# Two transformer stacks in one launch: activation buffers flattened, with an offset of their own per stage, and the first modulation computed on TensorE

## The chip, the cores and the metric

The kernel runs on one core of a Trainium2 chip, as one launch. The metric is the device time in microseconds (us); smaller is better. TensorE (PE) multiplies matrices, VectorE (DVE) and ScalarE (ACT) work elementwise, GpSimd (POOL) issues some transfers and adds a few tiles, SyncE (SP) issues the large weight transfers. SBUF is the on-chip memory of 128 partitions, PSUM holds the matmul results in 8 banks.

## The reference, cut to what matters

Two blocks of two layers each run one after the other on 256 tokens of 1024 features. The first block also carries 256 context tokens, so most of its matmuls have 512 columns; the rest of the program has 256. A layer is a feed-forward part, a mixer and a feed-forward part, each behind an RMS norm:

```python
def _pre(h, gain, shift, scale):
    return _rmsnorm(h, gain) * (1.0 + scale) + shift

def _swiglu(h, w_gate, w_up, w_down):
    return (jax.nn.silu(h @ w_gate) * (h @ w_up)) @ w_down

mx = (silu_c @ ada_w[i] + ada_b[i]).reshape(B, N_MOD, 1, D)    # nine shifts, scales and gates
fx = _swiglu(_pre(hx, norm_w[i, 0], mx[:, 0], mx[:, 1]), ...)  # first feed-forward part
hx = hx + 0.5 * mx[:, 2] * fx
```

All of this is float32. The modulation (`mx` for the tokens, `mc` for the context) is a matrix-vector product with a 1024 x 9216 matrix per layer of the first block. The very first norm needs its first two parts, shift and scale; the third, the gate, is needed only after the first feed-forward part. The second block has plain norms and no modulation. Its mixers are retention with dilated attention, and gated linear attention; those of the first block are grouped-query and differential attention.

## The kernel before

Activations lie transposed: features on the partitions, tokens along the columns. A product in float32 accuracy is made of three matmuls in the fast float32 format: activations and weights are each split into a high and a low part, and `three` (lines 726 to 728) adds high x high, low x high and high x low. The moving operand of these matmuls is an activation buffer: `XH`/`XL` for whatever a norm or a mixer hands on, `HH`/`HL` for the hidden features of a feed-forward part. The stationary operand is a 128 x 128 block of `WH` or `WL`, which PE loads ahead of each matmul (`LDWEIGHTS`, the profile's PEld). SP loads each weight tile into `raw`; ACT writes its high part (`high`, line 1225) and DVE the rest (`low`, line 1559) into four slots of `WH`/`WL`.

The work is a list of such products (`Gemm`). Kind "up" is gate and up projection of a feed-forward part, "res" a down or output projection that adds to the residual `xT`, "proj" a mixer's input projection. Each engine has its own program, written out in the same order, and they meet at semaphores. An "up" or "proj" step reads `XH`/`XL`; an output projection reads them too; a down projection reads `HH`/`HL`.

Where the buffers lie follows from their order and sizes in the program, for they are laid out one after the other. Each matmul's moving operand starts at its buffer's start plus a multiple of 1024 bytes in a partition, each weight block at its buffer's start plus a multiple of 512 bytes. So within 512 bytes one number describes a pair: how far the moving operand starts behind the weights. `XH` and `XL` start 0 bytes from `WH` and `WL`; `HH` and `HL` start 64 bytes before them (448 within 512). One small product in the last mixer has weight buffers of its own, `a_wh` and `a_wl` (lines 1104 to 1106, 24 matmuls); there `XH` and `XL` start 32 bytes behind the weights.

The start of the program makes twenty tiles of 128 features of the first modulation: eight of the shift, eight of the scale, four of the gate (the others follow beside the feed-forward parts). PE makes the shift from `f_nat` in two-row matmuls (`first_chunks`, line 709), which ACT copies out and PE turns (`first_turns`, line 719). DVE makes scale and gate by dot products over `f_t` (`first_dot`, line 1574; tiles 0 to 7 are the scale, 8 to 11 the gate). SP issues the transfers of `f_t`, `f_nat` and the first weights, POOL that of `xT`. Meanwhile ACT squares `xT` and PE sums the squares with `ones_d` (line 767). DVE then takes the reciprocal of the root (line 1589), splits the first three weight tiles (line 1559), ends its dot products, forms `scaleA` and makes the first operands (`tn` line 1773, `XL` line 1782, with `XH` by ACT, line 1370). Only then does the first matmul of the first "up" step run. Ahead of that step's loop DVE computes the gate tiles in one go (`first_gates`). Matmuls on plain float32 tiles stand as two instructions each in the trace.

Of the kernel before, what the change touches and what calls it, by code (L numbers as in the profile page):

```python
# [152 lines left out]
def build(nc, A):  # L153
    ctx = ExitStack()
    with ctx:
# [8 lines left out]
        XH = sb("XH", [P, DT, 2 * S], F32R)  # L164
        XL = sb("XL", [P, DT, 2 * S], F32R)
# [22 lines left out]
        hf = tn  # L188
        eps = sb("eps", [P, 1])
# [3 lines left out]
        root_seed = sb("root_seed", [P, 1])  # L193

# [7 lines left out]
        f_nat, f_t = arena(("f_nat", [P, 2, DT, 512], F32), ("f_t", [P, 12, D], F32))  # L202
        HH, HL = arena(("HH", [P, FT, 2 * S], F32R), ("HL", [P, FT, 2 * S], F32R))
# [40 lines left out]
        f_in = [sem(f"f_in{c}") for c in range(6)]  # L244
        F_IN = [(0, 32), (1, 32), (2, 64), (2, 64), (3, 64), (3, 64), (4, 32), (5, 32)]
# [51 lines left out]
        def x_in(k, t):  # L297
            return XH[:, k, 0:t], XL[:, k, 0:t]

        def x_scaled(k, t):  # L300

            return XH[:, k, S:S + t], XL[:, k, S:S + t]

        def hid_in(k, t):
            return HH[:, k, 0:t], HL[:, k, 0:t]

        def norm(t, weight, shift=None, mode="split"):
# [4 lines left out]
            n["mul0"] = state["mul"]  # L312
            n["pair"] = False
# [26 lines left out]
        def ffn(n, t, gate, wg, wu, wd, ada=((KH, None),)):  # L340
            ready, hid0, i0 = (lambda k: (n_low, n["h0"] + k + 1)), state["hid"], 0
            for iters, tile in ada:
                def src(i, kind, b, i0=i0):
                    return at((wg, wu)[b % 2], i * 2 + (2 * i0 + b // 2))
                add(Gemm("up", iters, DT, t, src, x_scaled if n["defer"] else x_in, ready, hid0=hid0, i0=i0, ada=tile,
                         scale=n if n["defer"] else None))
# [3 lines left out]
            add(Gemm("res", 2, FT, t, lambda i, _, b: at(f"{wd}{b % 3}", i * 4 + b // 3),  # L350
                     hid_in, lambda k: (hid_low, hid0 + k + 3), gate=gate, scale=n if n["defer"] else None))
# [3 lines left out]
        def proj(n, w, iters, t, dst, col0=0, groups=None, side=None):  # L355
# [3 lines left out]
                            x_scaled if n["defer"] else x_in, lambda k: (n_low, n["h0"] + k + 1), dst=dst,  # L359
# [27 lines left out]
        def mixer(m, n, projs, w_out, t, gate):  # L387
# [5 lines left out]
            out_proj(w_out, t, mix_ready[m], gate)  # L393
# [1135 lines left out]
        def _(dve):  # L1529
# [642 lines left out]
```

## Time and profile before

| | |
|---|---|
| Median of 3 runs | 2871.53 us (2865.33 to 2873.12) |
| The profiled execution's own time | 2864.01 us |
| Its span, first to last instruction | 2862.1 us |
| Mean granted TensorE clock | 0.99 |
| PE busy, PEld busy | 97%, 85% of the span |
| DVE busy, ACT busy | 63%, 42% |

A matmul's duration in the trace runs from its start to its modelled end and overlaps the next one's. How fast PE gets on is therefore read from the distance between starts: a stretch's length divided by the matmuls that start in it. The numbers of matmuls by stage come from the program.

### The profile page before, as it was taken

The numbers are of one execution on the slowest core, as the hardware profiler recorded it, in microseconds if no ns is written. First come the engines' busy times: TensorE is split into PE (matmuls) and PEld (weight loads), VectorE is DVE, ScalarE is ACT, GpSimd is POOL, SyncE is SP. The second block draws the span as 40 slices with busy tenths as digits, with TensorE's granted clock in tenths as the row PEclk, the third lists the DMA queues.
The fourth block names the chain that finished last, engine by engine and source line by source line (L and its number), as shares of the span: only waits on it lengthen the run. The fifth ranks groups of instructions, "written<-read, shape, count | busy, mean of one in ns | idle before, by whom it ended". The sixth has DMA issues, their size and how long they took to land.

```text
span 2862.1 us, 45825 instructions
## 1 busy us (share of the span) xinstructions
PE 2773.0 (97%) x17384; PEld 2432.9 (85%) x17384; DVE 1789.6 (63%) x2722; ACT 1216.0 (42%) x1818; POOL 202.4 (7%) x247
## 2 busy tenths in 40 slices
PE   6999999999999999999998999999989999999998
PEld 3888877678888888888885999999879999998998
DVE  6977334847875277732538655666666666667665
ACT  3333223743222233322336555554445556544553
POOL 0110010010110101001100101001000000000001
PEclk9999999999999999999999999999999999999999
DMA  7666332024764346623330565656425656653554
GB/s 267 207 196 190 107 101 81 9 74 140 214 195 124 108 145 196 191 89 96 108 96 23 155 182 184 185 171 221 121 86 176 179 189 185 184 172 96 171 178 137
DMA packets 119325, 424.29 MB, mean 148 GB/s; under 512 B 13408, under 2 KB 14448, under 8 KB 119072
## 3 DMA queue, kind: packets, MB, share of 16 engines
q1 hardware_dynamic: 98640, 351.32, 39.9%
q0 software_dynamic: 19520, 70.19, 8.1%
q8 instruction: 87, 1.43, 0.2%
q10 hardware_dynamic: 1040, 1.05, 0.1%
q14 instruction: 38, 0.31, 0.0%
HBM read 421.45 MB, written 1.05 MB: 148 GB/s over the span
## 4 chain that ended last, share of the span: by engine, by line
PE 87%; DVE 8%; ACT 2%; issue 2%; DMA 1%; SPq 1%; DVEq 0%; ACTq 0%
PE bank L726 28%; PE bank L728 28%; PE bank L727 28%; DVE WL L1559 1%; ACT WH L1225 1%; DVE a_prod L1574 1%; DVE rstd L1763 1%; DVE g_max L1865 1%; DMA f_nat<-in_ada_n 1%; DVE tn L1773 1%; DVE d_small L1927 1%; PE bank L859 1%; DVE XL L1782 0%; PE bank L963 0%; DVE g_p L1885 0%
## 5 line engine op out<-in xcount | busy, mean ns | idle before, releaser
L726 PE MATMUL bank<-XH,WH 128*128 128x256 f32 (+1 forms) x3776 | 1227.0, 325 | 33.6 <-DVE XL L1782 17.5
L727 PE MATMUL bank<-XL,WH 128*128 128x256 f32 (+1 forms) x3776 | 1215.3, 322 | 0.0
L728 PE MATMUL bank<-XH,WL 128*128 128x256 f32 (+1 forms) x3776 | 1215.1, 322 | 0.0
L1559 DVE TENSOR_TENSOR WL<-raw,WH 128x1024 fp32r<-128x1024 f32 (+1 forms) x664 | 804.6, 1216 | 641.7 <-ACT WH L1225 638.6
L1225 ACT ACTIVATE WH<-raw 128x1024 fp32r<-128x1024 f32 (+1 forms) x664 | 681.8, 1034 | 807.2 <-PE bank L728 801.6
L726 PEld LDWEIGHTS bank<-XH,WH 128*128 128x128 f32 x3776 | 722.8, 191 | 96.1 <-issue 24.3
L727 PEld LDWEIGHTS bank<-XL,WH 128*128 128x128 f32 x3776 | 723.1, 191 | 55.4 <-issue 3.1
L728 PEld LDWEIGHTS bank<-XH,WL 128*128 128x128 f32 x3776 | 723.0, 191 | 52.4
L726 PE MATMUL bank<-HH,WH 128*128 128x256 f32 (+1 forms) x1408 | 451.0, 320 | 0.0
L727 PE MATMUL bank<-HL,WH 128*128 128x256 f32 (+1 forms) x1408 | 450.9, 320 | 0.0
L728 PE MATMUL bank<-HH,WL 128*128 128x256 f32 (+1 forms) x1408 | 450.9, 320 | 0.0
L1619 DVE CUSTOM_DVE_ANT_0 a_prod<-a_rows,c_all 128x1024 bf16<-128x1024 f32 x248 | 303.0, 1222 | 4.5 <-DMA a_rows<-in_ada_t 0.2
L727 PEld LDWEIGHTS bank<-HL,WH 128*128 128x128 f32 x1408 | 264.0, 187 | 24.7
L728 PEld LDWEIGHTS bank<-HH,WL 128*128 128x128 f32 x1408 | 263.9, 187 | 24.4
L726 PEld LDWEIGHTS bank<-HH,WH 128*128 128x128 f32 x1408 | 264.0, 187 | 24.3
L684 POOL TENSOR_TENSOR sq<-sq 128x256 f32<-128x256 f32 (+1 forms) x72 | 89.8, 1248 | 1658.7 <-ACT sq L1311 1198.7
L1739 DVE TENSOR_TENSOR HL<-tn,HH 128x256 f32 (+3 forms) x176 | 91.9, 522 | 100.7 <-ACT HH L1316 100.7
L1237 ACT ACTIVATE sg<-bank 128x512 f32<-128x512 f32 (+1 forms) x88 | 47.8, 544 | 245.4 <-PE bank L728 245.3
L673 POOL DMA_DIRECT2D a_rows<-in_ada_t x124 | 65.8, 530 | 679.9 <-DVE a_acc L1619 643.7
L1316 ACT ACTIVATE HH<-tn 128x256 f32 (+3 forms) x176 | 86.4, 491 | 59.6 <-DVE tn L1671 59.6
L1671 DVE TENSOR_TENSOR tn<-sg,bank 128x256 f32<-128x256 f32 (+1 forms) x176 | 91.1, 518 | 21.3 <-PE bank L728 21.3
L1234 ACT ACTIVATE sg<-sg 128x256 f32<-128x256 f32 x88 | 36.8, 418 | 132.5 <-DVE sg L1663 132.4
(317 smaller groups left out, 1647.5 us busy)
## 6 DMA issues: line engine op xcount, KB each, us to landing
a_rows<-in_ada_t POOLq DMA_DIRECT2D x124, 512.0 KB, 4.1
raw<-in_ffn_w_gate SPq DMA_DIRECT2D x88, 512.0 KB, 3.7
raw<-in_ffn_w_up SPq DMA_DIRECT2D x88, 512.0 KB, 4.2
raw<-in_ffn_w_down SPq DMA_DIRECT2D x64, 512.0 KB, 3.7
raw<-in_ffn_pre_w_gate SPq DMA_DIRECT2D x44, 512.0 KB, 3.6
raw<-in_ffn_pre_w_up SPq DMA_DIRECT2D x44, 512.0 KB, 4.3
raw<-in_ffn_post_w_gate SPq DMA_DIRECT2D x44, 512.0 KB, 3.6
raw<-in_ffn_post_w_up SPq DMA_DIRECT2D x44, 512.0 KB, 4.2
```

Source lines behind the costliest of these rows:

```text
L673: pool.dma_start(a_rows[:, t % 2, :].rearrange("p (k n) -> p k n", k=DT), at("ada_t", t)).then_inc(ada_in[t % 2], 16)
L684: nc.gpsimd.tensor_tensor(sq[:, 0, 0:t], sq[:, 0, 0:t], sq[:, 1, 0:t], ALU.add).then_inc(sq_sum, 2 if k == 1 else 1)
L726: nc.tensor.matmul(o, WH[:, j % 4, k, :], high, start=start, stop=False)
L727: nc.tensor.matmul(o, WH[:, j % 4, k, :], low, start=False, stop=False)
L728: return nc.tensor.matmul(o, WL[:, j % 4, k, :], high, start=False, stop=stop)
L1225: nc.scalar.activation(WH[:, b, 0:g.depth(j), :], raw[:, b, 0:g.depth(j), :], ACTF.Copy).then_inc(h_done, 1)
L1237: nc.scalar.activation(sg[:, b // 2, 0:t], bank[b][:, 0:t], ACTF.Silu).then_inc(act_bank, 1)
L1316: nc.scalar.activation(HH[:, bass.ds(f, 1), 0:g.t], hf[:, half:half + 1, 0:g.t], ACTF.Copy).then_inc(hid_high, 1)
L1559: nc.vector.tensor_tensor(WL[:, b, 0:d, :], raw[:, b, 0:d, :], WH[:, b, 0:d, :].bitcast(F32), ALU.subtract).then_inc(split_done, 1)
L1619: nc.vector.tensor_tensor_reduce(out=a_prod[:, :], in0=a_rows[:, b % 2, :], in1=c_all[:, half, :], scale=1.0, scalar=0.0, op0=ALU.mult, op ...
L1671: nc.vector.tensor_tensor(hf[:, half, 0:t], sg[:, half, 0:t], bank[b][:, 0:t], ALU.mult).then_inc(dve_bank, 1)
L1739: nc.vector.tensor_tensor(HL[:, bass.ds(f, 1), 0:g.t], hf[:, half:half + 1, 0:g.t], HH[:, bass.ds(f, 1), 0:g.t].bitcast(F32), ALU.subtract ...
```

## The change

`XH` and `XL` become views into one flat buffer `x_all`, `HH` and `HL` views into `h_all`. Each has 512 bytes of padding, and each stage's view begins at an offset of its own, given in elements of 4 bytes: `NORM_X` by norm, `MIX_X` by mixer output, `FFN_H` by feed-forward part. A filler `skew` moves the start of the buffers behind it, so that `x_all` and `h_all` at offset 0 both start 0 bytes from `WH` within 512. `a_prod`, `csil` and the raw condition columns move into parts of `sq` and `sg` that are idle then.

In bytes from the weights, with the matmuls of each stage (three per product):

| stage | columns | before | after | matmuls |
|---|---|---|---|---|
| up, block 1 layer 1 first | 512 | 0 | 0 | 1056 |
| mixer 1 input, output | 512 | 0 | 32, 160 | 288, 192 |
| up, layer 1 second; layer 2 first | 512 | 0 | 64; 128 | 1056 each |
| mixer 2 input | 512 and 256 | 0 | 256 | 384 and 192 |
| mixer 2 output | 256 | 0 | 64 | 192 |
| up, layer 2 second | 256 | 0 | 448 | 1056 |
| up, block 2 layer 1 first | 256 | 0 | 128 | 1056 |
| mixer 3 input, output, next up | 256 | 0 | 320 | 672, 192, 1056 |
| up, block 2 layer 2 first | 256 | 0 | 32 | 1056 |
| mixer 4 input, output, next up | 256 | 0 | 480 | 576, 192, 1056 |
| down projections 1, 2, 3 | 512 | 448 | 0, 128, 256 | 528 each |
| down projections 4 to 8 | 256 | 448 | 416, 464, 256, 160, 384 | 528 each |

At the start, PE now makes shift and scale together (`first_chunk`): per 128 input features four matmuls write four 32-row blocks of one bank, the condition columns padded with zeros from 2 to 32. ACT copies the bank once and PE turns it with four transposes. Between the last chunks and behind the transposes stand idle matmuls (`keep_running`, 18 and 14). `xT` is now SP's first transfer, `f_nat` comes in eight transfers of 1 MB, and `c_all` and the four gate tiles of `f_t` come behind the first weights. DVE's scale dots are gone, and the gate dots stand one tile behind each of the first four rounds of the first "up" step (`gate_tile`).

```diff
-        XH = sb("XH", [P, DT, 2 * S], F32R)
-        XL = sb("XL", [P, DT, 2 * S], F32R)
+        X_PAD, H_PAD = 128, 128
+        x_all = sb("x_all", [P, 2 * DT * 2 * S + X_PAD], F32R)
...
+        skew = sb("skew", [P, 48])
+
+        def x_view(at, low):
+
+            at += DT * 2 * S if low else 0
+            return x_all[:, at:at + DT * 2 * S].rearrange("p (k n) -> p k n", k=DT)
+
+        NORM_X = (0, 8, 16, 32, 64, 112, 32, 80, 80, 8, 120, 120, 0)
+        MIX_X = (40, 16, 80, 120)
+        FFN_H = (0, 32, 64, 104, 116, 64, 40, 96)
...
-        (HH, HL) = arena(("HH", [P, FT, 2 * S], F32R), ("HL", [P, FT, 2 * S], F32R))
+        (h_all,) = arena(("h_all", [P, 2 * FT * 2 * S + H_PAD], F32R))
...
-            sp.dma_start(c_all[:, :, :], A["c_all"]).then_inc(call_loaded, 16)
-            for c in range(8):
-                sp.dma_start(f_t[:, c, :], A["ada_f"][c]).then_inc(f_in[F_IN[c][0]], 16)
-                k = 2 * (c % 4)
-                sp.dma_start(f_nat[:, c // 4, k:k + 2, :], A["ada_n"][c // 4, :, k:k + 2, :]).then_inc(f_in[F_IN[c][0]], 16)
+            sp.dma_start(xT[:, :, :], A["xT"].rearrange("(k p) n -> p k n", p=P)).then_inc(x_loaded, 16)
+            for k in range(DT):
+                sp.dma_start(f_nat[:, k, :], A["ada_n"][k]).then_inc(f_in[k], 16)
+                if 3 <= k < 6:
+                    sp.dma_start(raw[:, k - 3, :, :], gemms[0].src(0, "w", k - 3)).then_inc(raw_ready[k - 3], 16)
...
+            def first_chunk(k):
+
+                pe.wait_ge(f_in[k], 16)
+                for c in range(4):
+                    last = nc.tensor.matmul(bank[7][32 * c:32 * c + 32, :], csil[:, k, :], f_nat[:, k, c * 512:(c + 1) * 512],
+                                            start=k == 0, stop=k == DT - 1)
+                if k == DT - 1:
+                    last.then_inc(f_rows, 1)
...
-                dve.wait_ge(call_ready, 1)
-                for c in range(6):
-                    first_dot(c)
                 dve.wait_ge(n_root, 1)
                 link(nc.vector.reciprocal(rstd[:, :], rstd[:, :]))
                 for b in range(3):
                     low(gemms[0], 0, b)
-                for c in range(6, 8):
-                    first_dot(c)
-                first_keep(0, 8)
-                dve.wait_ge(ada_out, 2)
+                dve.wait_ge(f_rows, 2)
...
                 if g is gemms[0]:
-                    first_gates()
-                if g.kind == "res":
+                    dve.wait_ge(call_ready, 1)
+                    for i in range(4):
+                        body(g, i, (g, i + 1))
+                        gate_tile(i)
```

The order of instructions moves on three engines at the start. On PE, from its first instruction to the first matmul of the first "up" step, before (each row's last number is how often it stands):

```order
L709 MATMUL bank<-f_nat,csil 2x512 x4
L767 MATMUL bank<-sq,ones_d 128x512 x4
L709 MATMUL bank<-f_nat,csil 2x512 x4
L767 MATMUL bank<-sq,ones_d 128x512 x4
L709 MATMUL bank<-f_nat,csil 2x512 x8
L719 MATMUL bank<-ident,sg 128x2 x8
L726 MATMUL bank<-XH,WH 128x512
```

And now (the condition columns lie in `sg`, line 725 is `first_chunk`, 734 the transposes, 796 the idle matmuls):

```order
L781 MATMUL bank<-sq,ones_d 128x512 x4
L725 MATMUL bank<-f_nat,sg 32x512 x4
L781 MATMUL bank<-sq,ones_d 128x512 x4
L725 MATMUL bank<-f_nat,sg 32x512 x16
L796 MATMUL bank<-ident 128x128 x6
L725 MATMUL bank<-f_nat,sg 32x512 x4
L796 MATMUL bank<-ident 128x128 x6
L725 MATMUL bank<-f_nat,sg 32x512 x4
L796 MATMUL bank<-ident 128x128 x6
L725 MATMUL bank<-f_nat,sg 32x512 x4
L734 MATMUL bank<-ident,sg 128x128 x4
L796 MATMUL bank<-ident 128x128 x14
```

The chunks rose from 16 two-row to 32 thirty-two-row matmuls, and the squares went ahead of them.

On DVE, from the reciprocal to the first operands, before (twelve more dot products, 24 rows, stand ahead of these):

```order
L1589 RECIPROCAL rstd<-rstd 128x512
L1559 TENSOR_TENSOR WL<-raw,WH 128x1024 x3
L1574 ISA a_prod,f_acc<-f_t,c_all 128x1024
L1574 ISA f_acc 128x1
...
L1581 TENSOR_TENSOR mods<-f_acc,cols 128x16
L1598 SCALAR_TENSOR_TENSOR scaleA<-mods,cols 128x16
L1602 TENSOR_TENSOR mods<-bank,cols 128x16
L1604 MEMSET token 128x1
L1773 SCALAR_TENSOR_TENSOR tn<-xT,scaleA,rstd 128x256 x4
```

And now, where nothing stands ahead of the reciprocal but the setup:

```order
L1595 RECIPROCAL rstd<-rstd 128x512
L1578 TENSOR_TENSOR WL<-raw,WH 128x1024 x3
L1600 TENSOR_TENSOR mods<-bank,cols 128x4x4x2
L1604 SCALAR_TENSOR_TENSOR scaleA<-mods,cols 128x16
L1606 MEMSET token 128x1
L1784 SCALAR_TENSOR_TENSOR tn<-xT,scaleA,rstd 128x256 x4
```

No dot product is left between the weight split and `scaleA`; the gate dots went behind the rounds of the first step.

## Rows read from the trace of the kernel before

**Rows 1.** The page: busy time by engine, and the ending chain by engine.

```profile
PE 2773.0 (97%) x17384; PEld 2432.9 (85%) x17384; DVE 1789.6 (63%) x2722; ACT 1216.0 (42%) x1818; POOL 202.4 (7%) x247
...
PE 87%; DVE 8%; ACT 2%; issue 2%; DMA 1%; SPq 1%; DVEq 0%; ACTq 0%
```

**Rows 2.** Stages: stretch, length; busy (x) of PE, PEld, DVE, ACT, POOL; clock; DMA.

```profile
295.60:418.80 123.20, 123.20 (x529) 98.74 (x528) 38.10 (x50) 29.60 (x34) 10.75 (x6) 1.00 0.31 95
1018.80:1258.40 239.60, 239.56 (x1057) 198.38 (x1058) 175.58 (x264) 83.14 (x106) 18.00 (x34) 1.00 0.55 167
...
1729.50:1789.20 59.70, 59.70 (x529) 59.70 (x529) 35.57 (x40) 33.43 (x48) 7.79 (x6) 1.00 0.61 190
2334.60:2462.00 127.40, 127.40 (x1061) 127.29 (x1060) 80.97 (x114) 73.55 (x100) 0.00 (x0) 1.00 0.61 183
```

**Rows 3.** PE groups by shape, 1100 to 1380 us: count, busy, mean ns.

```profile
L726 PE MATMUL bank<-XH,WH 128*128 128x512 f32 x233 | 90.6, 389 | 0.0
...
L726 PE MATMUL bank<-HH,WH 128*128 128x512 f32 x174 | 68.6, 394 | 0.0
```

**Rows 4.** PE groups by shape, 1640 to 1780 us.

```profile
L726 PE MATMUL bank<-XH,WH 128*128 128x256 f32 x248 | 70.2, 283 | 0.0
L726 PE MATMUL bank<-HH,WH 128*128 128x256 f32 x150 | 41.4, 276 | 0.0
```

**Rows 5.** PE groups by shape, 600 to 635 us: mixer 1's output projection.

```profile
L728 PE MATMUL bank<-XH,WL 128*128 128x512 f32 x52 | 20.2, 389 | 0.0
```

**Rows 6.** PE in order of time, the small product: second and last of 24.

```profile
2538.34 0.28 PE L1105 MATMUL bank<-XL,a_wh 128*128 128x256 f32 x1
...
2540.90 0.28 PE L1106 MATMUL bank<-XH,a_wl 128*128 128x256 f32 x1
```

**Rows 7.** A PE group of the whole run: idle matmuls, each with its weight load.

```profile
L782 PE MATMUL bank<-ident 128*128 128x128 f32 x288 | 33.1, 275 | 0.0
```

**Rows 8.** DVE in order of time, 31 to 54 us.

```profile
37.66 3.35 DVE L1589 RECIPROCAL rstd<-rstd 128x512 f32<-128x512 f32 x1
...
44.45 1.22 DVE L1574 CUSTOM_DVE_ANT_0 a_prod<-f_t,c_all 128x1024 bf16<-128x1024 f32 x1
...
49.70 0.17 DVE L1581 TENSOR_TENSOR mods<-f_acc,cols 128x16 f32<-128x16 f32 x1
...
50.61 1.67 DVE L1773 SCALAR_TENSOR_TENSOR tn<-xT,scaleA,rstd 128x256 f32<-128x256 f32 x4
```

**Rows 9.** PE in order of time: the first matmuls of the first step.

```profile
53.49 0.77 PE L726 MATMUL bank<-XH,WH 128*128 128x512 f32 x1 [11.72 <-DVE XL L1782]
...
57.33 0.39 PE L726 MATMUL bank<-XH,WH 128*128 128x512 f32 x1
```

**Rows 10.** Transfers issued in the first 60 us: KB, median us to landing.

```profile
c_all<-in_c_all SPq DMA_DIRECT2D x1, 1024.0 KB, 5.3
```

**Rows 11.** The load that waited for the last `f_nat`, in order of time.

```profile
37.73 0.08 PEld L709 LDWEIGHTS bank<-f_nat,csil 128*2 128x2 f32 x1 [0.48 <-DMA f_nat<-in_ada_n]
```

**Rows 12.** Busy time by stretch: columns as in rows 2, GB/s last.

```profile
20.00:30.00 10.00, 10.00 (x19) 2.91 (x19) 4.94 (x8) 3.46 (x6) 0.00 (x0) 1.00 1.03 410
76.30:98.00 21.70, 21.28 (x95) 17.28 (x94) 21.49 (x32) 8.07 (x10) 2.65 (x5) 1.00 0.69 212
119.80:141.60 21.80, 21.80 (x98) 18.06 (x97) 17.35 (x26) 7.66 (x9) 2.12 (x4) 1.00 0.70 214
```

**Rows 13.** PE in order of time, 538.5 to 541 us: transposes, then column-block matmuls.

```profile
538.47 1.09 PE L963 MATMUL bank<-ident,g_p 128*128 128x128 f32 x8
539.49 1.09 PE L977 MATMUL bank<-g_pt,g_vn 128*64 128x128 f32 x16
```

**Rows 14.** PE in order of time, 32 to 42 us: `f_nat` chunks.

```profile
32.87 7.03 PE L709 MATMUL bank<-f_nat,csil 128*2 128x512 f32 x16
```

**Rows 15.** ACT in order of time, 19 to 41 us: the copy of modulation rows.

```profile
39.94 0.59 ACT L1364 ACTIVATE sg<-bank 2x512 f32<-2x512 f32 x1 [2.87 <-PE bank L709]
```

**Rows 16.** PE in order of time, 74 to 78 us: the first step's second round.

```profile
77.66 0.49 PE L726 MATMUL bank<-XH,WH 128*128 128x512 f32 x1 [0.42 <-DVE WL L1559]
```

More of the change, by code:

```diff
@@ L243, in build @@
         call_ready = sem("call_ready")
-        f_in = [sem(f"f_in{c}") for c in range(6)]
-        F_IN = [(0, 32), (1, 32), (2, 64), (2, 64), (3, 64), (3, 64), (4, 32), (5, 32)]
+        f_in = [sem(f"f_in{k}") for k in range(DT)]
         f_gates_in = sem("f_gates_in")
@@ L312, in norm @@
             n["mul0"] = state["mul"]
+            n["x"] = NORM_X[n["i"]]
             n["pair"] = False
@@ L350, in ffn @@
             add(Gemm("res", 2, FT, t, lambda i, _, b: at(f"{wd}{b % 3}", i * 4 + b // 3),
-                     hid_in, lambda k: (hid_low, hid0 + k + 3), gate=gate, scale=n if n["defer"] else None))
+                     hid_in(h_at), lambda k: (hid_low, hid0 + k + 3), gate=gate, scale=n if n["defer"] else None))
             state["hid"] += FT
@@ L626, in _ @@
                 if g is gemms[0]:
-                    for c in range(8, 12):
+                    sp.dma_start(c_all[:, :, :], A["c_all"]).then_inc(call_loaded, 16)
+                    for c in range(4):
                         sp.dma_start(f_t[:, c, :], A["ada_f"][c]).then_inc(f_gates_in, 16)
@@ L865, in norm_sums @@
                 for k in range(DT):
-                    if n["i"] == 0 and k % 4 == 0:
-                        first_chunks(k // 2, k // 2 + 2)
                     square_sum(n, k)
+                    if n["i"] == 0 and k == 3:
+                        first_chunk(0)
                 if n["i"] == 0:
-                    first_chunks(4, 8)
+                    for k in range(1, DT):
+                        first_chunk(k)
+                        if 4 <= k < DT - 1:
+                            keep_running(6, 5)
                     first_turns()
+                    keep_running(14, 5)
             def banks_free(g):
@@ L1301, in scaled_high @@
                 act.wait_ge(res_done, x_ready(n, k))
-                nc.scalar.activation(XH[:, k, S:2 * S], xT[:, k, 0:S], ACTF.Copy, scale=n["weight"](k, 0)).then_inc(n_high, 1)
+                nc.scalar.activation(x_high(n["x"])[:, k, S:2 * S], xT[:, k, 0:S], ACTF.Copy, scale=n["weight"](k, 0)).then_inc(n_high, 1)
             def square(n, k):
@@ L1361, in norm_act @@
                         high(gemms[0], 0, b)
-                    for h in range(2):
-                        act.wait_ge(f_rows, h + 1)
-                        nc.scalar.activation(sg[0:2, h, :], bank[7 - 2 * h][0:2, :], ACTF.Copy).then_inc(f_copied, 1)
+                    act.wait_ge(f_rows, 1)
+                    nc.scalar.activation(sg[:, 0, :], bank[7], ACTF.Copy).then_inc(f_copied, 1)
                 for k in range(DT):
@@ L1375, in norm_act @@
                         high(gemms[0], 0, 3)
+                if n["i"] == 0:
+                    act.wait_ge(call_loaded, 16)
+                    nc.scalar.activation(c_all[:, :, :], c_all[:, :, :], ACTF.Silu).then_inc(call_ready, 1)
             def dil_step(n):
```

162 lines of the change are left out of this document (76 added, 86 removed).

## The prediction

> **What bounds the kernel now.** The page first: PE is busy 97% of the span, and the chain of work that ended last is 87% PE [rows 1]. So time goes where PE's matmuls get nearer to each other, or where PE starts earlier. The second view is the busy time by stage, read against the program's matmul counts. The three down projections with 512 columns have 528 matmuls each; one takes 123.2 us, 233.3 ns from start to start. An up step with 512 columns has 1056 in 239.6 us, 226.9 ns. With 256 columns it is the other way round: 528 in 59.7 us, 113.1 ns, against 1056 in 127.4 us, 120.6 ns [rows 2]. PE is busy throughout and the granted clock is 1.00 (the 2.4 GHz level), where 512 columns fill 213 ns and 256 fill 107. So a matmul loses 6 to 20 ns that no wait explains, and the loss depends on the buffer.
>
> The third view, groups by shape, separates buffer from stage. With 512 columns a matmul lasts 389 ns from `XH` and 394 from `HH` [rows 3], with 256 columns 283 and 276 [rows 4]. Mixer 1's output projection has the banks and waits of a down projection but reads `XH`: 389 [rows 5]. So it goes with the operand buffer. A third case is the small product in mixer 4, `XH` and `XL` against other weight buffers: 22 distances in 2.56 us are 116.4 ns [rows 6], though the moving operand is the one that costs 120 elsewhere. What differs between the three is the place of the moving operand relative to the weights within 512 bytes: 0 bytes 227 and 120 ns, 448 bytes 233 and 113, 32 bytes 117 (256 columns alone). I use these five rounded prices.
>
> The start is bound by something else. PE's first product begins at 53.49 [rows 9], after a chain on DVE: reciprocal at 37.66, weight split, dot products from 44.45, modulation at 49.70, first operands at 50.61 [rows 8].
>
> **The change part by part: the offsets.** Each stage of the change's table is a number of matmuls times a difference of prices. An offset that has no row is priced by the nearest row, counted round the 512 bytes (halfway between two at equal distance); this is my choice.
>
> 256 columns, before at 120: the up step at 448 goes to 113: 1056 x -7 = -7.4 us. The one at 32 goes to 117: -3.2. At 320 (1920 matmuls) 448 is nearest: -13.4. At 480 (1824) 448 and 0 are equally near, 116.5: -6.4. At 128 (1056) and 64 (192, mixer output) 32 is nearest: -3.2 and -0.6. At 256 (192) 448: -1.3. Together -35.5.
>
> 256 columns, down projections, before at 113: 416, 464, 256 and 384 are nearest to 448: 0. At 160, nearest 32: 528 x +4 = +2.1.
>
> 512 columns, before at 227 for up and mixer steps: 0 keeps it; 32, 160, 64 and 128 are nearer to 0 than to 448: 0. At 256 (384 matmuls), nearest 448: +2.3. Down projections, before at 233: at 0 that is 528 x -6 = -3.2, at 128 the same, at 256 nearest 448: 0. Together -4.1.
>
> The sum is -35.5 + 2.1 - 4.1 = -37.5 us. The bounds: only three stages have a price of their own, -7.4, -3.2 and -3.2 = -13.8. If every other offset has the faster row's price, X at 256 columns gives 5184 x -7 = -36.3, two down projections -6.3, the rest 0: -56.4 in all. If every other has the slower one's, 2976 matmuls with 512 columns cost +6 (+17.9) and the 2640 of the late down projections +7 (+18.5): +22.6 in all. All of it lies on the path, since PE has no cover there.
>
> One cover has to hold: at a faster PE the splits must keep up. In the up step of 127.4 us DVE is busy 81.0 and ACT 73.6 [rows 2], so a stretch of 120 stays PE's.
>
> **The start.** SP's queue has 1 MB less ahead of the last `f_nat` piece (2 + 8 + 1.5 MB of `xT`, `f_nat`, weights against 12.5). At 410 GB/s [rows 12] that is 2.6 us: it landed at 37.7 [rows 11], so now near 35.1. `xT` lands early: the first 1 MB took 5.3 us [rows 10], so 2 MB about 8, and squares, root, reciprocal and weight splits are done before 35. The last chunk is eight instructions of 7.03 / 16 = 0.44 us [rows 14]. In a row that is 3.5 us; but in the trace sixteen matmuls that alternate between two column blocks last 1.09 us, no longer than eight transposes of the same columns [rows 13], so blocks overlap in pairs: five steps, 2.2 us. Then 0.6 for ACT's copy [rows 15], 1.1 for four transposes of two instructions [rows 13] and 0.4 (my estimate) for hand-overs: DVE begins at 39.4. From there to the first product it took 3.8 us before [rows 8, 9], less one modulation add (0.4): 42.8. That is 10.7 us earlier.
>
> The first nine matmuls took 3.84 us (53.49 to 57.33) [rows 9], against 9 x 0.227 = 2.04 later: 0.427 us for 512 columns is the 1.2 GHz level, after 11.7 idle us. Now idle matmuls run up to about a microsecond before the product: -1.8. In the second round PE waited 0.42 us for a weight split [rows 16], because DVE's eight gate dots (1.22 each, [rows 8]) stood ahead of it: -0.4. The gate dots now cost DVE two of them, 2.6 us, in each of four rounds. A round without backlog has DVE busy 17.35 of 21.8 [rows 12], so 19.9 fit and PE doesn't see them. If that cover were gone, each round would lose what exceeds 21.8. The 32 added chunk matmuls and 32 idle ones lie before the data or behind the transposes, while PE waits for DVE. The `c_all` activation moved behind the first operands on ACT; DVE waits for it after its last operand, some 8 us before the second round needs a split: nothing. `xT` leaves POOL's queue, whose next transfer waits for the chunks as before; the small tiles moved into `sq` and `sg` keep their sizes and are used while those are idle: nothing, and at most one of DVE's writes of 1.2 us if they were not.
>
> Sum of the start: -10.7 - 1.8 - 0.4 = -13 us. Bounds: if column blocks of 32 rows don't overlap, a chunk costs 3.5 us; squares (16 of 0.44) and eight chunks are then 35 us of PE from about 10 on, with the idle ones 39, and the product starts no earlier: 0. If transfers end 2 us sooner: -15.
>
> **The sum.** -37.5 - 13 = -50.5 us. The profiled execution took 2864.0 us (2 more than its span), which gives 2813.5. The median of the runs shown is 7.5 us above it, so the prediction for the median is 2821.
>
> **The rivals.**
> A, the forecast: the offset sets the price, the nearest row is a fair guess. With the start between -8 and -15 and the offsets between -56 (the lower bound) and -10, its own range is 2800 to 2853.
>
> B, the offset does nothing: what differs between `XH` and `HH` is something else that moves with neither. Then only the start is left: 2871.5 - 13 = 2858.5. For it speaks that no row shows one stage at two offsets; against it the small product, where the same operand is 4 ns faster beside other weights. The Trainium skill, "SBUF — State Buffer", section "Who interferes with whom", states that PE reads the moving operand and the weights through two independent ports and that PE and ACT wait on nobody; by it the place of one operand beside the other would not matter. The trace of before shows distances of 227 and 233 ns at equal shape and clock, which that rule alone would not give.
>
> C, slower: the three priced rows are no guide, and most new offsets fall on the slow side, 233 with 512 columns and 120 with 256. Up to +22.6 - 13 = +9.6: 2881. It decides as soon as the offsets cost more than 13 us. For it speaks that the direction turns round between 512 and 256 columns, so an offset good for one need not be good for another; against it that the steps with 256 columns start from the slowest of three prices.
>
> D, most offsets free PE of the loss: 512 columns at the 213 ns that the clock allows, 256 at the 113 of the best row, near which a weight load alone lies (288 idle matmuls with one each in 33.1 us, 115 [rows 7]). That is 2976 x -14 = -41.7, down projections -3.2 - 21.1, X at 256 columns -36.3 - 10.6: -112.9, with the start 2871.5 - 126 = 2745.5. No row shows 512 columns below 227.
>
> E, the start gains nothing, because 32-row blocks don't overlap: 2871.5 - 37.5 = 2834.
>
> **How the numbers follow.** A 0.60, B 0.10, C 0.08, D 0.12, E 0.10. A change of 0.3%, 8.6 us, is about what this measurement can tell from none. A, D and E are faster, and six tenths of B, whose 13 us would shrink below 8.6 with a weak start: 0.88; I give 0.86 for what A may lose. Same 0.07, slower 0.07. The range leaves out C and most of D: 2768 to 2862.
>
> **What would show it.** Each stage's distance between starts, or the mean duration of its group: 276 or 283 of 256 columns, 389 or 394 of 512. Sure steps are the first down projection (389), the up step at 448 (276) and that at 32 (279). The others tell whether the nearest row was a guide. At the start, the first product near 43 us at a distance of 0.23 from the beginning, and no DVE-caused idle time of PE in its first five rounds. I am wrong if a stage at 0 and one at 448 bytes keep their old prices, or if equal offsets have different prices.

## The result and the profile after

The changed kernel takes 2856.28 us (median of 5 runs, 2850.61 to 2859.75), the kernel before 2869.31 (2864.59 to 2873.12): a ratio of 0.9955, 95% interval 0.9937 to 0.9972. The forecast was 2821. The gain is there, but it is 13 us and not 50. The profiled execution took 2859.75 us, its span is 2857.8.

The page of the changed kernel first, busy time and the ending chain (answers to [rows 1]): PE is as full as it was, and its busy time went up by 3 us, with 84 matmuls more.

```profile
PE 2776.0 (97%) x17468; PEld 2443.7 (86%) x17468; DVE 1770.0 (62%) x2690; ACT 1206.2 (42%) x1808; POOL 200.0 (7%) x246
...
PE 89%; DVE 6%; ACT 2%; issue 1%; DMA 1%; SPq 0%; DVEq 0%; ACTq 0%
```

Busy time by stage, columns as in [rows 2]: the first step with 512 columns, the first down projection (H at 0), the third up step (X at 128), a 256-column down projection (H at 416) and the 256-column up step at 32.

```profile
40.80:280.20 239.40, 239.40 (x1056) 198.23 (x1057) 202.38 (x311) 76.79 (x101) 22.24 (x42) 1.00 0.65 199
280.20:400.00 119.80, 119.80 (x531) 99.18 (x530) 38.22 (x51) 29.58 (x34) 10.76 (x6) 1.00 0.33 97
1005.80:1251.30 245.50, 245.48 (x1057) 199.06 (x1058) 175.69 (x264) 83.03 (x106) 17.99 (x34) 1.00 0.54 163
1717.60:1780.40 62.80, 62.80 (x532) 62.80 (x531) 35.77 (x40) 33.39 (x48) 7.77 (x6) 1.00 0.61 183
2327.40:2451.50 124.10, 124.10 (x1062) 123.99 (x1061) 80.06 (x114) 74.24 (x100) 0.00 (x0) 1.00 0.63 188
```

Against [rows 2] the first down projection lost 3.4 us and the up step at 32 lost 3.3, as forecast; but the third up step grew by 5.9 us and the 256-column down projection by 3.1, and both were forecast to stay. The groups by shape (answers to [rows 3, 4]), in stretches of five stages, H at 0, X at 128, X at 448, H at 416, X at 32:

```profile
L742 PE MATMUL bank<-h_all,WL 128*128 128x512 f32 x148 | 57.6, 389 | 0.0
...
L742 PE MATMUL bank<-x_all,WL 128*128 128x512 f32 x202 | 79.7, 395 | 0.0
...
L741 PE MATMUL bank<-x_all,WH 128*128 128x256 f32 x171 | 48.1, 281 | 0.0
...
L741 PE MATMUL bank<-h_all,WH 128*128 128x256 f32 x155 | 43.5, 281 | 0.0
...
L740 PE MATMUL bank<-x_all,WH 128*128 128x256 f32 x287 | 80.1, 279 | 0.0
```

389 and 279 are the two sure values that came. The third sure one did not: X at 448 was to last 276 ns, as H did there in [rows 4], and lasts 281.

The start, in order of time (answers to [rows 8, 9, 11, 13, 15]): last chunk, copy, transposes, modulation, first product.

```profile
34.86 1.07 PE L725 MATMUL bank<-f_nat,sg 128*32 128x512 f32 x8 [0.80 <-DMA f_nat<-in_ada_n]
...
35.99 0.60 ACT L1379 ACTIVATE sg<-bank 128x512 f32<-128x512 f32 x1 [5.98 <-PE bank L725]
...
36.64 0.65 PE L734 MATMUL bank<-ident,sg 128*128 128x128 f32 x4 [0.72 <-ACT sg L1379]
...
37.34 0.19 DVE L1600 TENSOR_TENSOR mods<-bank,cols 128x32 f32<-128x32 f32 x1 [6.07 <-PE bank L734]
...
40.78 0.47 PE L740 MATMUL bank<-x_all,WH 128*128 128x512 f32 x1 [0.36 <-DVE x_all L1793]
```

The first product begins at 40.78 instead of 53.49 and goes on at 0.23 us a matmul. No wait of PE shows from there to 165 us, so the 0.42 us of [rows 16] are gone. The first step's last matmul starts at 280.04 instead of 295.16: the start brought 15.1 us.

So the offsets took something back. By stage, from the first to the last start of its matmuls in the two traces:

| stages (bytes of offset) | before, us | after, us | forecast | measured |
|---|---|---|---|---|
| H 512 columns (0, 128, 256) | 123.0, 123.0, 123.0 | 119.5, 122.5, 119.5 | -6.4 | -7.5 |
| mixer 1 with the second up step (32, 160, 64); third up step (128) | 456.7, 239.3 | 462.8, 245.2 | 0 | +12.0 |
| mixer 2's input (256) | 26.7, 96.0 | 26.7, 96.0 | +1.0 | 0 |
| X 256 columns (64 and 448; 128; 320; 32; 480) | 156.2, 128.3, 297.0, 127.4, 267.4 | 153.4, 126.9, 293.6, 124.0, 267.2 | -34.2 | -11.2 |
| H 256 columns (416, 464, 256, 160, 384) | 5 x 59.7 | 62.5, 62.8, 63.2, 62.5, 63.2 | +2.1 | +15.7 |
| sum | | | -37.5 | +9.0 |

The stages with a mixer in them hold waits that vary: the one of 267.4 lasts 270.7 and 272.0 in other runs with X at 0. So +9.0 is good to some 5 us: the two traced executions are only 4.3 us apart, where the medians are 13.0 apart. The down projections and the single up steps hold no such waits; at equal offsets they agree between runs within 0.1 us.

### The profile page after: what moved, and what is told of

Same layout as the page of the kernel before. It is cut to its first block, busy times and chain, and to the rows that moved or that the text cites. A ratio compares the mean times of both kernels' runs of the same rounds, so it can differ in the third digit from the quotient of the medians.

```text
span 2857.8 us, 45977 instructions
## 1 busy us (share of the span) xinstructions
PE 2776.0 (97%) x17468; PEld 2443.7 (86%) x17468; DVE 1770.0 (62%) x2690; ACT 1206.2 (42%) x1808; POOL 200.0 (7%) x246
## 4 chain that ended last, share of the span: by engine, by line
PE 89%; DVE 6%; ACT 2%; issue 1%; DMA 1%; SPq 0%; DVEq 0%; ACTq 0%
PE bank L740 28%; PE bank L742 28%; PE bank L741 28%; DMA f_nat<-in_ada_n 1%; DVE WL L1578 1%; ACT WH L1241 1%; DVE rstd L1774 1%; DVE g_max L1876 1%; DVE d_small L1938 1%; PE bank L873 1%; PE bank L981 0%; PE bank L958 0%; DVE g_p L1896 0%; DVE tn L1784 0%; DVE x_all L1793 0%
## 5 line engine op out<-in xcount | busy, mean ns | idle before, releaser
L740 PE MATMUL bank<-x_all,WH 128*128 128x256 f32 (+1 forms) x3776 | 1225.6, 325 | 23.1 <-DVE x_all L1793 6.2
L742 PE MATMUL bank<-x_all,WL 128*128 128x256 f32 (+1 forms) x3776 | 1212.5, 321 | 0.0
L741 PE MATMUL bank<-x_all,WH 128*128 128x256 f32 (+1 forms) x3776 | 1211.2, 321 | 0.0
L740 PEld LDWEIGHTS bank<-x_all,WH 128*128 128x128 f32 x3776 | 714.5, 189 | 87.0 <-issue 11.5
L741 PEld LDWEIGHTS bank<-x_all,WH 128*128 128x128 f32 x3776 | 714.4, 189 | 58.9 <-issue 3.1
L742 PEld LDWEIGHTS bank<-x_all,WL 128*128 128x128 f32 x3776 | 715.6, 190 | 57.2
L741 PE MATMUL bank<-h_all,WH 128*128 128x256 f32 (+1 forms) x1408 | 454.9, 323 | 0.0
L742 PE MATMUL bank<-h_all,WL 128*128 128x256 f32 (+1 forms) x1408 | 454.9, 323 | 0.0
L740 PE MATMUL bank<-h_all,WH 128*128 128x256 f32 (+1 forms) x1408 | 454.9, 323 | 0.0
L1625 DVE CUSTOM_DVE_ANT_0 sq<-a_rows,c_all 128x1024 bf16<-128x1024 f32 x248 | 303.1, 1222 | 4.3
L740 PEld LDWEIGHTS bank<-h_all,WH 128*128 128x128 f32 x1408 | 266.2, 189 | 21.5
L742 PEld LDWEIGHTS bank<-h_all,WL 128*128 128x128 f32 x1408 | 266.2, 189 | 21.5
L741 PEld LDWEIGHTS bank<-h_all,WH 128*128 128x128 f32 x1408 | 266.2, 189 | 21.4
L1745 DVE TENSOR_TENSOR h_all<-tn,h_all 128x256 f32 (+3 forms) x176 | 91.9, 522 | 106.5 <-ACT h_all L1332 106.5
```

The costliest lines, as they stand in the source:

```text
L740: nc.tensor.matmul(o, WH[:, j % 4, k, :], high, start=start, stop=False)
L741: nc.tensor.matmul(o, WH[:, j % 4, k, :], low, start=False, stop=False)
L742: return nc.tensor.matmul(o, WL[:, j % 4, k, :], high, start=False, stop=stop)
L1625: nc.vector.tensor_tensor_reduce(out=a_prod[:, :], in0=a_rows[:, b % 2, :], in1=c_all[:, half, :], scale=1.0, scalar=0.0, op0=ALU.mult, op ...
L1745: nc.vector.tensor_tensor(h_view(g.h_at, True)[:, bass.ds(f, 1), 0:g.t], hf[:, half:half + 1, 0:g.t], h_view(g.h_at, False)[:, bass.ds(f, ...
```

## The experiments

Two theories. P1: each offset has one price, and the guessed prices were wrong. P2, R in the later runs: an offset can have more than one spacing (distance between starts), and which one holds, here called the regime, depends on more than the offset. All runs keep the changed kernel's start.

**The old offsets with the new start.**

```diff
-        NORM_X = (0, 8, 16, 32, 64, 112, 32, 80, 80, 8, 120, 120, 0)
-        MIX_X = (40, 16, 80, 120)
-        FFN_H = (0, 32, 64, 104, 116, 64, 40, 96)
+        NORM_X, MIX_X, FFN_H = (0,) * 13, (0,) * 4, (112,) * 8
```

> The changed kernel with every X offset 0 and every H offset 448 bytes, as the kernel before had them, so that only the start differs from before. Theory T1 (the start brought about 15 us and the new offsets took some 2 to 9 back): 2851 to 2857 us, 12 to 18 below before; in it the 512-column down projections again last 123.0 us, the 256-column ones 59.7, the 256-column up step of X about 127.4. Theory T2 (the offsets brought something and the start less than its 15): 2860 us or more. If the 256-column down projections stay above 62 us although H is at 448 again, then not the offset but the place of the weight buffers (moved by 512 bytes) or the new buffer sets their price.

Measured: 2853.63 us (2851.56 to 2854.91) against 2868.05, ratio 0.9951 (0.9938 to 0.9965). Theory T1 holds. The start is worth 14.4 us, and the new offsets, by what each kernel gained on its own runs of before, cost 14.4 - 13.0 = 1.4, which the intervals do not tell from nothing. By the stages of the two traces they cost 4.3. Two down projections of this run, with 512 and 256 columns, stand where they stood before:

```profile
280.40:403.60 123.20, 123.20 (x530) 98.74 (x529) 38.15 (x50) 29.59 (x34) 10.81 (x6) 1.00 0.32 95
1716.00:1775.80 59.80, 59.80 (x529) 59.80 (x529) 35.48 (x40) 33.43 (x48) 7.76 (x6) 1.00 0.61 190
```

So the moved weight buffers and the new flat buffers change no price.

**Everything at 0.** `FFN_H = (0,) * 8` beside X at 0.

> Every X and every H at 0 bytes. P1: 227 ns with 512 columns and 120 with 256 in all stages, the down projections with 256 columns at 63.4 us instead of 59.7, those with 512 at 119.5. P2: H with 256 columns at 0 differs from 120 by more than 1.5 ns.

Measured: 2857.63 us (one run). The same two stages, now at 0:

```profile
280.20:400.00 119.80, 119.80 (x530) 99.23 (x529) 38.16 (x51) 29.58 (x34) 10.76 (x6) 1.00 0.33 97
1706.10:1769.50 63.40, 63.40 (x531) 63.40 (x529) 35.76 (x40) 33.39 (x48) 7.77 (x6) 1.00 0.59 180
```

One stage at two offsets, all else equal: 3.4 us less with 512 columns, 3.6 more with 256. The offset does act, and at 0 X and H have one price.

**Everything at 448.** All three tables at 112 elements.

> Every X and every H at 448 bytes. Theory P1 (the offset against the weights within 512 bytes alone sets the price): X with 256 columns goes to the 113 ns that H has at 448, X with 512 columns to 233. Theory P2 (the price at an offset is another for X than for H): X with 256 columns stays at 117.8 ns, as the changed kernel's step at 448, while H has 113. Theory P3 (the kind of stage decides: many steps of k into one bank against few): the up steps of X show 117.8 and the output projections of X, which are built like a down projection, 113.

Measured: 2866.92 us (one run). None of the three theories is right as written. Four of the five 256-column down projections take 62.1 us, and one 59.7, at one offset, from one buffer, in one kernel. The first and the fourth by busy time, and then their groups by shape:

```profile
1739.00:1801.20 62.20, 62.20 (x531) 62.20 (x530) 35.67 (x40) 33.39 (x48) 7.75 (x6) 1.00 0.60 184
...
2464.50:2524.40 59.90, 59.90 (x531) 59.90 (x530) 37.28 (x48) 30.63 (x41) 4.44 (x6) 1.00 0.62 191
```

```profile
L740 PE MATMUL bank<-h_all,WH 128*128 128x256 f32 x176 | 49.5, 281 | 0.0
...
L740 PE MATMUL bank<-h_all,WH 128*128 128x256 f32 x176 | 48.6, 276 | 0.0
```

X does the same: 427 matmuls in 50 us of one up step, 443 in 50 us of another.

```profile
1627.00:1677.00 50.00, 50.00 (x427) 50.00 (x426) 30.09 (x37) 30.71 (x42) 0.00 (x0) 1.00 0.67 206
2375.00:2425.00 50.00, 50.00 (x443) 50.00 (x443) 33.92 (x49) 32.38 (x44) 0.00 (x0) 1.00 0.66 199
```

The distances between starts are 113.3 ns in one regime and 117.8 in the other, constant over hundreds of matmuls. The regime changes only where something else stands between two matmuls (a pause, a norm's sums, the start of a loop), and each down projection has the regime in which its up step ended, five times in five. With 512 columns there are two patterns too, 233 throughout or 231 and 236 in turn, of one mean.

**A sweep**, one offset for each stage.

> One offset for each stage. X with 512 columns at 448 bytes (first up step, first mixer), 192 and 320; X with 256 columns at 448, 96, 224, 192, 352; H with 512 columns at 32, 192, 384; H with 256 at 448, 0, 32, 64, 480. P1: equal offsets have equal prices within 1 ns for X and H (448: 113 and 233; 0: 120; 32: 116.7), and H at 480 about the 118.3 ns that X has at 480 in the changed kernel. P2: X and H differ by more than 2 ns at one offset.

Measured: 2879.67 us (one run). H with 256 columns at 448, behind an X at 448 in the 117.8 regime, took 62.1 us; at 0 63.2, at 32 61.5, at 64 62.1, at 480 62.4. X with 512 columns at 448 cost 233 ns, at 192 233, at 320 229. X with 256 columns cost 120.0 at 96 and at 352 and 118.3 at 224; at 192 it began at 113.3 and went on at 117.8 behind one distance of 217 ns at the start of the loop. P1 misses at 448; 0 has its 120, 32 its 116.7 and 480 its 118.3. P2 misses too: in this run and the changed kernel X and H have equal prices at 0, 32, 448 and 480.

**A lead-in at 0.** Six matmuls ahead of the stages, everything at 448. (A piece is the 24 matmuls that use one weight tile; four pieces make one iteration of an up step.)

```diff
+                if g.t == S and ((g.down and first and j == 0) or (g.kind == "up" and j == (3 if first else 0))):
+                    for _ in range(6):
+                        nc.tensor.matmul(bank[7][:, 0:S], WH[:, j % 4, 0, :],
+                                         WH[:, j % 4, 0:4, :].rearrange("p k n -> p (k n)")[:, 0:0 + S], start=True, stop=True)
```

> Everything at 448 bytes as in the run with all offsets 448, and six extra matmuls of 256 columns into an unused bank, their moving operand at 0 bytes from the weights, ahead of each 256-column down projection, of the fourth piece of each 256-column up step and of each of its later iterations. Their output is not used. Theory R (an offset of 448 has two regimes, 113.3 and 117.8 ns; which one holds is carried from matmul to matmul and set by what runs just ahead): behind a run at 0 bytes the 113.3 holds, as it did for H behind X at 0 in every down projection of the kernel before, so all five down projections come to about 59.7 + 0.7 us and the four up steps' later iterations to 113.3 ns. Theory S (the regime is set by the stage's place in the program, or falls at random at each start): four of the five down projections stay at 62.1 + 0.7 us, as they were without the lead-in.

**A lead-in at 448**, the same but `[:, 112:112 + S]`.

> The same lead-in with its moving operand at 448 bytes from the weights instead of 0. Theory R: a lead-in at the same offset carries the regime on, so that 117.8 stays 117.8 across the starts of down projections: most of them at 62.1 + 0.7 us. A rival to R, that any short interruption sets the faster regime: all five at 59.7 + 0.7, as behind the lead-in at 0.

Measured, behind a lead-in at 0: all five down projections at 59.7 us, all up steps at 113.3 from the first lead-in on. The first and the last down projection:

```profile
1744.10:1803.90 59.80, 59.80 (x530) 59.80 (x529) 35.05 (x39) 32.96 (x48) 7.76 (x6) 1.00 0.63 188
...
2807.60:2867.40 59.80, 59.80 (x530) 59.80 (x529) 30.60 (x37) 24.27 (x31) 8.03 (x6) 1.00 0.48 146
```

Behind a lead-in at 448 the regime goes on as it was. The first of these up steps holds 117.8 through all its lead-ins and hands it to its down projection, the second holds 113.3 and hands that on:

```profile
1640.00:1690.00 50.00, 50.00 (x427) 50.00 (x426) 26.02 (x32) 27.95 (x38) 0.00 (x0) 1.00 0.57 174
...
1745.80:1808.00 62.20, 62.20 (x531) 62.20 (x530) 35.33 (x39) 32.95 (x48) 7.77 (x6) 1.00 0.60 182
1830.00:1880.00 50.00, 50.00 (x443) 50.00 (x443) 32.11 (x46) 29.63 (x40) 0.00 (x0) 1.00 0.65 191
...
1937.70:1997.50 59.80, 59.80 (x530) 59.80 (x529) 40.90 (x55) 29.31 (x41) 4.44 (x6) 1.00 0.61 189
```

Two of the five down projections are at 62.1; I had expected most, but the up steps ahead of the other three had entered at 113.3 by themselves. That any interruption sets the faster regime is refuted by the two. The cleanest pair is the first lead-in of the first and of the last up step: ahead of it both steps run at 117.8 in both runs; behind six matmuls at 0 bytes they go on at 113.3, behind six at 448 at 117.8. At the other places the lead-ins at 0 found 113.3 and left it. The times, 2882.14 and 2894.41 us (one run each), hold 60 lead-ins of some 0.7 us each.

**H at other offsets, behind X at 0.**

> Every X at 0 bytes, H with 512 columns at 64, 320 and 256, H with 256 columns at 64, 192, 320, 448 and 32. Theory Q (offsets that are odd multiples of 64 bytes behave alike, with the two regimes; behind X at 0 the faster one): 59.7 us at 64, 192, 320 and 448. Rival: 448 alone has the faster regime, the others last 61 to 62.5 us.

Measured: 2852.85 us (one run). Down projections at 64, 192, 320, 448:

```profile
1707.20:1769.40 62.20, 62.20 (x531) 62.20 (x530) 35.79 (x40) 33.40 (x48) 7.80 (x6) 1.00 0.60 184
1897.80:1957.60 59.80, 59.80 (x530) 59.80 (x529) 41.48 (x56) 29.71 (x41) 4.45 (x6) 1.00 0.61 190
2254.30:2316.50 62.20, 62.20 (x531) 62.20 (x530) 37.69 (x48) 30.62 (x41) 4.45 (x6) 1.00 0.62 184
2444.00:2503.90 59.90, 59.90 (x530) 59.90 (x529) 37.22 (x48) 30.65 (x41) 4.44 (x6) 1.00 0.63 190
```

Theory Q falls: 192 behaves as 448, 64 and 320 do not; nor is 448 alone. H at 32, the last of them, took 62.1 us, 117.8 ns a matmul, where the sweep had 116.7: 32 has two spacings as well. With 512 columns 64 and 320 took 120.6 us, 256 took 119.5.

**The changed kernel's own offsets with lead-ins at 0**, loops of the 256-column stages written out.

> The changed kernel with its own offsets, its 256-column loops written out, and six extra matmuls at 0 bytes ahead of the fourth piece of each 256-column up step and ahead of each 256-column down projection (their output is not used). It asks whether the prices at the other offsets were wrong only because a slow regime was entered. If so (and the nearest row was a fair guide): X at 448 and 320 and H at 416, 464 go to 113.3 ns, X at 480 to about 116.5, and the time falls by some 20 us to 2836 in spite of 7 us of lead-ins. If only X at 448 has a second regime: that step goes to 113.3 (4.5 us less in its up step), all else stays within 1 ns, and with the lead-ins the time is 2855 to 2862.

Measured: 2861.26 us (2857.97 to 2864.62), ratio 0.9977 (0.9967 to 0.9986). By the time it is the second case of the expectation. 50 us of the step at 448, and 50 us of the step at 320:

```profile
1630.00:1680.00 50.00, 50.00 (x443) 50.00 (x443) 28.95 (x36) 30.13 (x43) 0.00 (x0) 1.00 0.63 196
2160.00:2210.00 50.00, 50.00 (x427) 50.00 (x426) 33.31 (x48) 30.66 (x43) 0.00 (x0) 1.00 0.63 194
```

The step at 448 is 3.9 us shorter, but that can't be put down to its lead-in. Ahead of the lead-in, which starts at 1602 us, the step ran at 113.3 already; in the changed kernel it ran at 117.8 from the same place on. 7.5 us each, this run and then the changed kernel:

```profile
1594.30:1601.80 7.50, 7.50 (x69) 7.50 (x68) 5.12 (x12) 4.48 (x8) 0.00 (x0) 1.00 0.00 0
...
1593.60:1601.10 7.50, 7.50 (x66) 7.50 (x65) 5.32 (x13) 4.34 (x7) 0.00 (x0) 1.00 0.00 0
```

Which regime a step enters behind a norm's pause varied between the runs, and no run shows why. H at 416, 464 and 256 stays at 62.5 to 63.2. Nor is 448 alone: H at 160 went from 62.5 to 61.8 us and H at 384 from 63.2 to 62.5, 1.3 ns a matmul each, which is more than the 1 ns that I had allowed. The former:

```profile
2454.40:2516.30 61.90, 61.90 (x530) 61.90 (x529) 36.89 (x46) 30.15 (x41) 4.43 (x6) 1.00 0.62 185
```

No offset but 448 came to 113 here, so two things were wrong with the prices, not one.

**A better table.** X and H with 512 columns at 0, X with 256 at 32, H with 256 at 448.

> X with 512 columns and H with 512 columns at 0 bytes, X with 256 at 32, H with 256 at 448, with the changed kernel's start. If each price found so far holds wherever it is used (227 ns at 0, 116.7 at 32, 113.3 for H at 448): 3 x 3.5 us less in the 512-column down projections and some 5000 matmuls x 3.3 ns less in the 256-column steps than with the old offsets, about 2827 us. If behind X at 32 bytes H at 448 falls into its slower regime: 5 x 2.4 us more, 2839. If 32 bytes has a slower regime too, up to 2843.

Measured: 2821.96 us (2820.48 to 2823.66), ratio 0.9840 (0.9826 to 0.9853). The best case of the three, 5 us below its estimate: behind X at 32, H at 448 takes 59.7 us five times in five. X at 32 takes 116.7 ns in four of its five up steps; in the other it goes to 117.8 behind a distance of 149 ns at the start of the loop. 50 us of that step, and of one at 116.7:

```profile
2330.00:2380.00 50.00, 50.00 (x427) 50.00 (x426) 32.44 (x46) 30.06 (x40) 0.00 (x0) 1.00 0.63 191
1820.00:1870.00 50.00, 50.00 (x431) 50.00 (x430) 32.23 (x45) 31.19 (x42) 0.00 (x0) 1.00 0.63 188
```

The small product of mixer 4 settles a rival here: that the place of the moving operand alone sets the price, whatever the weights. Its weights `a_wh` share the start of their memory with the feed-forward buffer and moved with it by 64 bytes within 512: they began 32 bytes before `WH` and now begin 32 behind. So X at 32 bytes from `WH` is at 0 bytes from `a_wh`. From the second to the last of its 24 matmuls:

```profile
2500.16 0.28 PE L1123 MATMUL bank<-x_all,a_wh 128*128 128x256 f32 x1
...
2502.80 0.28 PE L1124 MATMUL bank<-x_all,a_wl 128*128 128x256 f32 x1
```

22 distances in 2.64 us are 120.0 ns, the price of 0, while the same buffer costs 116.7 beside `WH`. In the changed kernel, where X at 480 is at 448 from `a_wh`, the product has 117.6, near one of the two spacings of 448.

**X at 448 too, led in.** 512 columns at 0, 256 at 448; one lead-in of six, or none, or of two matmuls ahead of an up step's fourth piece.

```diff
-                if g.side:
+                if g.side or g.t == S:
                     for i in range(1, g.iters):
                         turn(i, False)
```

> X and H with 512 columns at 0 bytes, with 256 columns at 448. The 256-column up steps have one lead-in of six matmuls at 0 bytes, ahead of their fourth piece, and their later iterations (with those of the 256-column output and down projections) are written out instead of looped, so that no loop start interrupts PE. Theory R (the regime is carried from matmul to matmul until something interrupts): 113.3 ns in all five 256-column up steps from the fourth piece on and in all five down projections behind them; against the run with X at 32 some 4 ns x 5 x 1000 less and 4 us for the lead-ins: about 2803 us. If the regime is lost at some iterations all the same: 2810 to 2825.

> The same without the lead-in. Theory R: each 256-column up step stays from its fourth piece to its end, and the down projection behind it too, in the one regime that it starts in, 113.3 or 117.8; with some steps in the slower, each 7.2 us longer with its down projection: 2800 to 2836 us, and no step that changes the regime in its later iterations.

> As the run with six lead-ins, with two of them. Theory R, if two matmuls at 0 bytes are enough to set the regime: 113.3 ns in all five up steps, 2.4 us less than with six. If two are not enough, some steps stay at 117.8.

Measured: with six 2803.63 us (2802.30 to 2804.08), ratio 0.9772 (0.9758 to 0.9786); without 2833.30; with two 2838.27 (one run each). One up step with its down projection, with six and without (stretches, columns as in [rows 2]):

```profile
2287.60:2409.00 121.40, 121.40 (x1069) 121.30 (x1069) 80.22 (x114) 74.39 (x100) 0.00 (x0) 1.00 0.62 193
2409.00:2468.80 59.80, 59.80 (x530) 59.80 (x529) 37.17 (x48) 30.66 (x41) 4.44 (x6) 1.00 0.61 192
```

```profile
2302.70:2427.80 125.10, 125.10 (x1063) 125.00 (x1062) 80.50 (x114) 74.05 (x100) 0.00 (x0) 1.00 0.60 187
2427.80:2489.90 62.10, 62.10 (x530) 62.10 (x529) 37.54 (x48) 30.59 (x41) 4.43 (x6) 1.00 0.61 186
```

With six all five up steps end at 113.3, without lead-ins one of five, with two none. Two are not just too few to set the faster regime: all five steps ran at 113.3 up to the two matmuls and at 117.8 from there on, in three distances of 345 ns together. The first step, ahead of its pair and behind it:

```profile
1579.10:1586.60 7.50, 7.50 (x68) 7.50 (x68) 5.18 (x12) 4.49 (x8) 0.00 (x0) 1.00 0.00 1
1587.60:1595.10 7.50, 7.50 (x66) 7.50 (x65) 6.06 (x8) 6.16 (x10) 0.00 (x0) 1.00 0.61 190
```

My expectation for the run without was that a step keeps the regime of its fourth piece. Four steps lost it at the first matmul of their second iteration. In order of time, DVE's weight split there, and PE with the weight load of that matmul:

```profile
2313.30 1.23 DVE L1578 TENSOR_TENSOR WL<-raw,WH 128x1024 fp32r<-128x1024 f32 x1 [1.44 <-ACT WH L1241]
...
2314.53 0.28 PE L742 MATMUL bank<-x_all,WL 128*128 128x256 f32 x1
...
2314.58 0.19 PEld L740 LDWEIGHTS bank<-x_all,WH 128*128 128x128 f32 x1
...
2314.64 0.33 PE L740 MATMUL bank<-x_all,WH 128*128 128x256 f32 x1
2314.81 0.28 PE L741 MATMUL bank<-x_all,WH 128*128 128x256 f32 x1
```

The split ends at 2314.53, 0.05 us before the weight load of the matmul that waits for it, and one distance is 164 ns (in the rounded rows 0.17) instead of 113. It is so in all four steps, with 0.05 us each time; in the remaining step, whose split ended 0.6 us before the matmul, there is no hitch. The 960 matmuls from there on, and the 528 of the down projection, run at 117.8. So a hitch of 51 ns costs 960 x 4.5 + 528 x 4.5 = 6.7 us. That the late split caused the hitch is read from these times; no run moved the split alone. With six lead-ins no such hitch shows, and four of the five steps were at 113.3 ahead of them already; only the first came at 117.8 and was turned. So in that run the lead-ins mostly gave the split 0.7 us more; that they also set the regime is shown by the pair of lead-ins at 0 and 448.

## Why the prediction failed, point by point

**The start: right in its mechanism, 2 us short.** Forecast 10.7 us earlier, measured 12.7; the matmuls at the low clock and the second round's wait went as forecast, and with them the start came to 15.1 us where 13 were forecast. The last piece landed at 34.9 (35.1 forecast). What was too long were the last chunk, 1.07 us for 2.2 (the column blocks of 32 overlap more than in pairs), and the transposes, 0.65 for 1.1. From there to the product it is 3.4 us, as forecast. The added chunk matmuls are 16 and not 32 (32 are their instructions); no term of the sum hangs on it. Rival E is out.

**The offset sets the price: right as far as it goes.** The run at 0 against the run with the old offsets moves one stage by 3.4 and 3.6 us with the offset alone. Rival B, that the offset does nothing, gave 2858.5, 2 us from the measured time, and its mechanism is refuted: in B no stage moves, in the trace nine stages got longer or shorter by 3 us and more, and the sum is near zero by chance. So it is luck, too, that the measured time lies within the stated 2768 to 2862: the offsets, forecast at three quarters of the gain, brought none of it. The Trainium skill's rule cited with it ("SBUF — State Buffer", section "Who interferes with whom"), two independent ports for the moving operand and the weights, would by itself have these stages equal; the measurement, 119.5 against 123.0 us, decides against such use of it.

**The step that failed is the price list: an offset that has no row is priced by the nearest row.** It was -37.5 us and came to between +1.4 (timed runs) and +9.0 (stages). It failed in two ways.

First, the row it took for 448 was one of two. H at 448 had 113 ns in all five down projections before [rows 2], but each followed an X at 0 without a pause, and there H at 448 took 59.7 us each time, in the kernel before and in two of the runs. X at 448 in the changed kernel entered at 117.8 and stayed. The text's own condition, "if equal offsets have different prices", came true. In terms of the sum: -7.4 forecast for that step; the stretch that holds it came to -2.8, and was 3.9 us shorter again in the run in which the step entered at 113.3.

Second, and larger, nearness was no guide. 416 and 464, 32 and 16 bytes from 448, gave 118.7 and 119.2, where 113 was assumed: with 256, 160 and 384 that is +15.7 instead of +2.1. 320, 480 and 128 gave 118 to 119, 1 to 2 ns below 120: -5.0 instead of -23.0. With 512 columns 32, 64 and 128 cost 229 to 233, where 227 was assumed: +12.0. At 192, as far from 448 as can be, stands another 113. What the prices do repeat is 256 bytes: in every pair of offsets 256 apart that the runs hold, the spacings agree (256 columns: 0 and 256, 64 and 320, 96 and 352, 192 and 448, 224 and 480, and in one of two spacings 128 and 384, 160 and 416; 512 columns: 0 and 256, 64 and 320, 128 and 384, 192 and 448). Counted so, 256 would have had the row of 0, but 416, 464, 320, 480 and 128 still no row.

Rival C had this mechanism (most new offsets on the slow side) and the price of the wrong size: its bound of +22.6 took every unpriced offset at the worst row. The offsets cost a part of that, less than the start brought. Rival D is out: no offset gave 512 columns below 226.7.

The cover held: no wait of PE shows in the 256-column up steps beyond those at their first pieces.

## What to carry to other kernels

Where a trace shows one distance at one offset, the price belongs to the offset and to what ran ahead of it; one row is no price list, and an offset between two rows must be run. When two stages at equal shape, clock and offset differ by a few per cent throughout, look at the distance between starts at the place where it changes, and at what stands there. Here two offsets (0 with 512 columns, 448 with 256), with six matmuls at 0 ahead and the loops written out, made of the changed kernel's 13 us a gain of 66.

## What the runs showed of the hardware

- Lasting spacings with 256 columns, a weight load for each matmul and the clock at 1.00: 113.3 or 117.8 ns at 448 and 192, 116.7 or 117.8 at 32, 118.7 or 117.3 at 160, 120.0 or 118.7 at 384; 120.0 alone was seen at 0, 96, 256 and 352, 117.8 alone at 64 and 320, 118.7 at 128 and 416, 118.3 at 224 and 480, 119.2 at 464.
- 512 columns: 226.7 ns at 0 and 256, 229 at 64 and 320, 232 to 233 at 32, 128, 192, 384 and 448. Offsets 256 bytes apart agree in every pair.
- At 448 a spacing lasted for 1488 matmuls, over a change of buffer and of bank. One hitch of 51 ns turned 113.3 into 117.8 four times in four. Length alone does not say it: a distance of 217 ns at the same place left 113.3 as it was in the run with all at 448 and ended it at 192 in the sweep.
- At 448, six matmuls at 0 bytes turned 117.8 into 113.3 at each of the three places that ran at 117.8; six at 448 bytes left it, at two of these places. Two at 0 bytes turned 113.3 into 117.8 at five of five. What in PE keeps the state is not shown, nor why six and two act in opposite ways.
